# Batching the key products of each head in a hybrid linear-attention layer on eight cores

## The chip, the cores and the metric

The kernel runs on the 8 cores of one Trainium2 chip. Each core computes 64 of the 512 tokens and reads all weights itself. The metric is device time in microseconds (us) of the slowest core. TensorE (PE) multiplies matrices; VectorE (DVE), ScalarE (ACT) and GpSimd (POOL) do the elementwise work; SyncE (SP) issues nearly all transfers.

## The reference

One layer: RMSNorm, one input projection whose columns feed 4 heads of gated linear attention (GLA) and 8 heads of a gated recurrence (HGRN2), a SiLU gate for each, RMS normalisation per head, an output projection, the residual, a last RMSNorm. Cut to its core:

```python
h = rmsnorm(x, norm_w)
gq, gk, gv, gg, glr, hq, hf, hi, hg = split(h @ w_in)
log_a = log_sigmoid(glr @ gla_w_up + gla_b_up) / 16
o_a = head_rmsnorm(attention(gq, gk, gv, log_a)) * silu(gg)         # 4 heads, key 128, value 256
f = lb + (1 - lb) * sigmoid(hf)
o_b = head_rmsnorm(attention(hq, 1 - f, hi, log(f))) * silu(hg)     # 8 heads, key 128, value 128
x = rmsnorm(x + concat(o_a, o_b) @ w_out)
```

`attention` is causal, with a decay that multiplies along time and separately for each key column, so that a score needs the running sum of the logarithms of the decay.

## The kernel before, in words

Each core holds a window of 512 tokens: its own 64 first, then the past in reversed order. Keys and decays are needed for the whole window; queries and gates only for the own 64 ("own products").

**The stream.** `make_stream` lists all pieces of 512 KB in the order of their use, and every engine walks this one list. Piece ("x", i) is a part of the window, transposed; ("C", 7, q) are the GLA keys' weights; ("K", h, 0) and ("K", h, 1) are the two halves of the key weights of HGRN2 head h (4 to 11); ("C", g, q) are eight pieces for each of seven groups of own columns; ("H", i) are the window's rows (the "r pieces"); V and O are value and output weights. Before the change one K piece alternates with three or four C pieces.

**Rooms.** A ring of 9 rooms in SBUF receives the pieces (`make_slots`; `SLOT`, `BEFORE`). SP (L382, L404) issues the pieces strictly in stream order; each waits until the piece that had its room is done with. From the first r piece on (`LATE`), 5 more rooms are there, over the split weights, so these wait until the last key product, K(11,1), is through.

**Key products (L451).** Weights and window are split in two parts, high and low, so that three fast passes give full precision: 24 matmuls of 128x512 a half head. The split of a piece is an ACT copy (L797) and a DVE subtraction (L1024), into three buffers in turn. PE waits for `lo_ok` before each half.

**Own products (L500).** 4 matmuls a piece, straight from the room. A finished group is copied by ACT (L859), transposed on PE (`turn`, L516), scaled by DVE (L1126), and the gates get their logarithms and exponentials.

**The chain of a head.** When both halves of a head are done, DVE reads the logits out of PSUM (`head_keys`, L1078), ACT takes Abs, Exp, Ln (L831 to L833), DVE combines (L1103), ACT takes Exp and Ln (L839, L840), DVE makes running sums (L1083, L1084), ACT makes the keys (L847) and the decay (L853), DVE multiplies them (L1116).

**Scores.** After each group of four heads DVE and ACT prepare six levels of pairs (`pair_args` L1164, `pair_scale` L1180), PE multiplies (`scores`: L578, L587, L592), and DVE and ACT write the result into `mixer`.

**Order.** Steps that are no pieces are hung into the stream by tables of positions (`GLA_POS`, `HG_POS`, `LATE_POS`, `turn_at`, `score_pos`): at position 40.5 a step stands behind the engine's part in piece 40 and ahead of that in piece 41. Each engine runs its list in order, so one late step holds all behind it.

**After the keys.** ACT (L790) and DVE (L1019) split the r pieces into `r_hi` and `r_lo`, in the room of the split window `h`; PE mixes the scores with them (`mix`, L618), then come the value weights (L641) and the output (L684, L691).

**Start.** PE warms up (`warm_up`, L711), while SP fetches the first half of x and ACT's own queue fetches the parameters and two parts of the first weights (L924, L927).

Of the kernel before, what the change touches and what calls it, by code (L numbers as in the profile page):

```python
# [50 lines left out]
WARM = 12, 5  # L51
# [73 lines left out]
GLA_POS = [dict(keys=3, z=6, scan=6, decay=8, scale=9), dict(keys=3, z=7, scan=8, decay=10, scale=11),  # L125
           dict(keys=3, z=9, scan=11.2, decay=12, scale=15.4), dict(keys=3, z=11.9, scan=13, decay=15, scale=17)]
HG_POS = dict(keys=4, log_sig=5, sig=6, log=8, scan=10, decay=11, hg_keys=11, scale=14)
LATE_POS = {4: dict(keys=9.2, log_sig=10, sig=11, log=13, scan=16, decay=17, hg_keys=22, scale=24),
            5: dict(log_sig=9, sig=10, log=12, scan=14, decay=15, hg_keys=16, scale=18),
            6: dict(keys=7, log_sig=8, sig=9, log=10, scan=12, decay=13, hg_keys=14, scale=16),  # L130
            8: dict(hg_keys=15, scale=17),
            10: dict(hg_keys=13, scale=16),
            11: dict(log_sig=7, sig=8, log=10.5, scan=12.5, decay=13.5, hg_keys=13.4, scale=14.5)}
# [10 lines left out]
def turn_at(g):  # L144

    return c_at(g) + (3 if g in (1, 3) else 0)


def pos(h, what):
    if h < GLA_H:  # L150
        return LAST_X + GLA_POS[h][what]
    return k_at(h) + LATE_POS.get(h, HG_POS).get(what, HG_POS[what])

# [29 lines left out]
def hymba_kernel(nc, xs, ws, lrx, wup2, par_d, xo, fn, out):  # L183
    with ExitStack() as ctx:
# [12 lines left out]
        def sem(name):  # L197
# [70 lines left out]
                ("late3", place["keys"] + 4 * PIECE), ("late4", place["cum"]))]  # L268
# [20 lines left out]
        raw_in = [sem(f"raw_in{s}") for s in range(ROOMS)]  # L289
# [56 lines left out]
        def score_pos(g):  # L346

            if g == 0:
                n = LAST_X
                return dict(args=n + 18, exp=n + 19, scale=n + 22, scores=n + 26, own=n + 30, gap=1, step=1)  # L350
            if g == 1:
                n = pos(4 * g + 3, "scan")
                return dict(args=n, exp=n + 1, scale=n + 4, scores=n + 6, own=n + 9, gap=1, step=1)
# [90 lines left out]
        def _(pe):  # L444
# [43 lines left out]
            def own_product(n, g, q):  # L488
# [7 lines left out]
                for kk in range(2):  # L496
                    k = 2 * q + kk
                    for s, rows in enumerate(SIDES):
                        c = kk * 512 + s * 256
                        mm = pe.matmul(c_banks[g % 2][rows, 0:256], h_own[:, k, :], raw[:, r, c:c + 256],  # L500
                                       start=(k == 0), stop=(k == KT - 1))
# [52 lines left out]
            def scores(g):  # L554
# [11 lines left out]
                if g in (0, 2):  # L566
# [155 lines left out]
            for g in range(OWN_GROUPS):  # L722
                at({0: AT[("C", 1, 5)], 5: c_at(6), 6: v_piece(0, 0) + 1}.get(g, turn_at(g) + 6), turn, g)
# [34 lines left out]
        def _(act):  # L758
            step = Steps(act, a_step)

            def split(n):
# [24 lines left out]
                if piece[0] == "H":  # L786
# [3 lines left out]
                    act.activation(r_hi[:, :, c], raw[:, r, :].rearrange("p (j c) -> p j c", j=JT),  # L790
# [6 lines left out]
                act.activation(w_hi[:, w % SPL, c], raw[:, r, c], ACT.Copy).then_inc(hi_ok, 1)  # L797
# [127 lines left out]
            for part in range(2):  # L925
                c = slice(part * 256, (part + 1) * 256)
                act.dma_start(raw[:, 0, c], ws[0][:, c]).then_inc(w_half[part], 16)  # L927
# [10 lines left out]
            at(LAST_X + 1, inverse_rms)  # L938
            at(LAST_X + 5, bounds)
# [9 lines left out]
            for g in range(OWN_GROUPS):  # L949
                at(c_at(g) + 6 if g < OWN_GROUPS - 1 else c_at(g) + 8, copy_own, g)  # L950
                if g in gates:
                    last = g == OWN_GROUPS - 1
                    at(turn_at(g) + (14 if last else 11), gate_log_sig, gates.index(g), g)
                    at(turn_at(g) + (14.5 if last else 12), gate_exp, gates.index(g))
# [34 lines left out]
        def _(dve):  # L989
            step = Steps(dve, v_step)  # L990

            def split(n):
# [24 lines left out]
                if piece[0] == "H":  # L1017
                    c = slice(piece[1] * 256, (piece[1] + 1) * 256)
                    dve.tensor_tensor(r_lo[:, :, c], raw[:, r, :].rearrange("p (j c) -> p j c", j=JT),  # L1019
# [4 lines left out]
                dve.tensor_tensor(w_lo[:, w % SPL, c], raw[:, r, c], w_hi[:, w % SPL, c],  # L1024
# [246 lines left out]
            at(LAST_X + 3.5, rs_columns)  # L1271
            at(LAST_X + 15.3, bounds)
            for h in range(GLA_H):
                at(pos(h, "keys"), head_keys, h)
# [9 lines left out]
            for g in range(OWN_GROUPS):  # L1284
                at(turn_at(g) + (9 if g < OWN_GROUPS - 1 else 14), own_columns, g)
                if g in gate_groups:
                    at(turn_at(g) + 14.3 if g == OWN_GROUPS - 1 else turn_at(g) + 11, gate_log_sig, gate_groups.index(g))
                    at(turn_at(g) + 14.6 if g == OWN_GROUPS - 1 else turn_at(g) + 13, gates, gate_groups.index(g), g)
# [100 lines left out]
```

## Time and profile before

| | us |
|---|---|
| runs of the kernel before, median of 3 | 355.48 |
| lowest and highest of them | 354.63, 412.3 |
| the profiled execution, its own time | 355.22 |
| span of the slowest core in it | 353.5 |
| spans of the eight cores | 351.7 to 353.5 |
| PE busy in the span | 344.1 (97%) |
| DVE, ACT busy | 167.8 (47%), 129.6 (37%) |
| DMA | 86.27 MB, mean 244 GB/s |

All times below are counted from the start of the span of core 7. The execution's own time is 1.7 us over the span. Engines overlap, so busy times don't add up to the span; what counts is which engine the others wait for in a stretch.

### The profile page before, as it was taken

The numbers are of one execution on the slowest core, as the hardware profiler recorded it, in microseconds if no ns is written. First come the engines' busy times: TensorE is split into PE (matmuls) and PEld (weight loads), VectorE is DVE, ScalarE is ACT, GpSimd is POOL, SyncE is SP. The second block draws the span as 40 slices with busy tenths as digits, with TensorE's granted clock in tenths as the row PEclk, the third lists the DMA queues.
The fourth block names the chain that finished last, engine by engine and source line by source line (L and its number), as shares of the span: only waits on it lengthen the run. The fifth ranks groups of instructions, "written<-read, shape, count | busy, mean of one in ns | idle before, by whom it ended". The sixth has DMA issues, their size and how long they took to land.

```text
span 353.5 us, 6025 instructions; the slowest of 8 cores (351.7 to 353.5 us)
## 1 busy us (share of the span) xinstructions
PE 344.1 (97%) x2482; PEld 262.7 (74%) x2482; DVE 167.8 (47%) x319; ACT 129.6 (37%) x201; POOL 27.0 (8%) x64
## 2 busy tenths in 40 slices
PE   7999999999999999999999999999999999999993
PEld 6688888777777877777877769889778886867551
DVE  2789935488482467570563429865313040200112
ACT  2887502566161667360466345433000010001202
POOL 7893001000000000000000000000000000000000
PEclk9999999999999999999999999999999999999998
DMA  6999840299888577788488799999999918689972
GB/s 164 325 319 347 310 130 2 89 248 277 291 208 284 154 231 241 241 240 237 128 234 239 269 289 317 320 343 337 225 346 320 326 61 249 228 248 301 333 249 60
DMA packets 24875, 86.27 MB, mean 244 GB/s; under 512 B 2960, under 2 KB 3344, under 8 KB 24848
## 3 DMA queue, kind: packets, MB, share of 16 engines
q1 hardware_dynamic: 24336, 85.47, 77.6%
q10 hardware_dynamic: 512, 0.42, 0.7%
q8 instruction: 19, 0.31, 0.4%
q14 instruction: 8, 0.07, 0.1%
HBM read 85.35 MB, written 0.52 MB: 243 GB/s over the span
## 4 chain that ended last, share of the span: by engine, by line
PE 93%; DMA 4%; ACT 1%; DVE 1%; ACTq 0%; issue 0%; DVEq 0%
PE kb L451 25%; PE four L618 19%; PE four L641 8%; PE cb L500 6%; PE kb L470 6%; PE tb L500 6%; PE kb L684 4%; PE cb L470 3%; PE tb L470 3%; DMA raw<-ws 2%; PE kb L691 2%; PE four L578 2%; PE four L691 2%; DMA raw<-xs 2%; PE four L523 1%; PE kb L578 1%
## 5 line engine op out<-in xcount | busy, mean ns | idle before, releaser
L451 PE MATMUL kb<-h,w_split 128*128 128x512 f32 x384 | 92.0, 395 | 0.0
L451 PEld LDWEIGHTS kb<-h,w_split 128*128 128x128 f32 x384 | 70.9, 188 | 18.8 <-issue 4.2
L618 PE MATMUL four<-mixer,r_hi 128*128 128x256 f32 (+1 forms) x256 | 63.4, 339 | 0.2 <-DVE r_lo L1019 0.2
L618 PEld LDWEIGHTS four<-mixer,r_hi 128*128 128x128 f32 x256 | 43.5, 190 | 7.7 <-issue 3.0
L618 PE MATMUL four<-mixer,r_lo 128*128 128x256 f32 (+1 forms) x128 | 43.0, 336 | 0.0
L1024 DVE TENSOR_TENSOR w_split<-raw,w_split 128x1024 fp32r<-128x1024 f32 (+1 forms) x24 | 29.0, 1206 | 4.8 <-ACT w_split L797 2.7
L500 PE MATMUL cb<-raw,h_own 128*64 128x256 f32 x256 | 29.7, 382 | 0.0
L797 ACT ACTIVATE w_split<-raw 128x1024 fp32r<-128x1024 f32 (+1 forms) x24 | 24.7, 1031 | 4.6 <-PE tb L470 4.1
L618 PEld LDWEIGHTS four<-mixer,r_lo 128*128 128x128 f32 x128 | 24.3, 190 | 2.5
L500 PEld LDWEIGHTS cb<-raw,h_own 128*64 128x64 f32 x256 | 17.7, 137 | 10.1 <-issue 1.9
L470 PE MATMUL kb<-h,w_split 128*128 128x512 f32 x96 | 24.3, 391 | 0.9 <-ACT w_split L777 0.9
L500 PE MATMUL tb<-raw,h_own 128*64 128x256 f32 x192 | 22.8, 383 | 0.0
L470 PEld LDWEIGHTS kb<-h,w_split 128*128 128x128 f32 x96 | 17.9, 188 | 5.1 <-ACT w_split L777 1.1
L500 PEld LDWEIGHTS tb<-raw,h_own 128*64 128x64 f32 x192 | 13.1, 137 | 8.4 <-issue 2.6
L1223 DVE TENSOR_SCALAR mixed_late<-four,par 128x512 f32<-128x512 f32 x8 | 6.0, 751 | 27.4 <-PE four L618 27.4
L906 ACT ACTIVATE o_out<-four 128x512 f32<-128x512 f32 x2 | 1.2, 598 | 48.4 <-PE four L641 48.4
L684 PE MATMUL kb<-raw,mixed 128*64 128x512 f32 x64 | 14.2, 592 | 0.0
L470 PE MATMUL cb<-h,w_split 128*128 128x512 f32 x48 | 13.3, 391 | 0.3 <-ACT w_split L777 0.3
L470 PE MATMUL tb<-h,w_split 128*128 128x512 f32 x48 | 13.2, 389 | 0.0
L1084 DVE TENSOR_TENSOR_SCAN cum<-scan_ones,t 128x448 f32<-128x448 uint8 x12 | 12.8, 1067 | 0.0
L1009 DVE SCALAR_TENSOR_TENSOR h<-x_raw,par,h 128x512 fp32r<-128x512 f32 x16 | 11.4, 751 | 2.3 <-ACT h L779 2.3
L1116 DVE TENSOR_TENSOR keys<-keys,cum 128x447 f32<-128x447 f32 x12 | 7.4, 622 | 10.7 <-ACT keys L847 9.6
(174 smaller groups left out, 421.5 us busy)
## 6 DMA issues: line engine op xcount, KB each, us to landing
raw<-ws SPq DMA_DIRECT2D x135, 512.0 KB, 8.8
raw<-xs SPq DMA_DIRECT2D x8, 512.0 KB, 9.9
late<-ws SPq DMA_DIRECT2D x8, 512.0 KB, 13.4
x_raw<-xs SPq DMA_DIRECT2D x7, 512.0 KB, 14.2
x_raw<-xs SPq DMA_DIRECT2D x2, 256.0 KB, 6.7
x_res<-xo SPq DMA_DIRECT2D x2, 256.0 KB, 12.7
fnb<-fn SPq DMA_DIRECT2D x2, 256.0 KB, 13.2
out<-y_fin SPq DMA_DIRECT2D x3, 128.0 KB, 2.6
```

The costliest lines, as they stand in the source:

```text
L451: mm = pe.matmul(bank[:, :], a[:, s, cs], b[:, k, :], start=(k == 0 and j == 0), stop=(k == KT - 1 and j == 2))
L470: mm = pe.matmul(k_banks[h][:, :], a[:, s, c:c + P], b[:, k, :], start=(k == 0 and j == 0), stop=(k == KT - 1 and j == 2))
L500: mm = pe.matmul(c_banks[g % 2][rows, 0:256], h_own[:, k, :], raw[:, r, c:c + 256], start=(k == 0), stop=(k == KT - 1))
L578: mm = pe.matmul(to[first:P, :], keys[:, h, j * P + first:(j + 1) * P], q_dec[:, h * OWN:(h + 1) * OWN], start=True, stop=True)
L618: mm = pe.matmul(to, r[:, j, bs], moving, start=(j == 0 and step == 0), stop=(j == JT - 1 and step == 2))
L641: mm = pe.matmul(v_banks[MIX[i][0]][rows, to + low * width:to + (low + 1) * width], mixed_slots[place_of(i)][:, e, h * OWN:(h + 1) * OWN], ...
L684: mm = pe.matmul(kb[0][rows, :], mixed[:, b, :], rooms[r][:, s * 512:(s + 1) * 512], start=(b == 0), stop=(b == 15))
L691: mm = pe.matmul(bank[rows, 0:256], mixed[:, b, :], rooms[r][:, c:c + 256], start=(b == 0), stop=(b == 15))
L797: act.activation(w_hi[:, w % SPL, c], raw[:, r, c], ACT.Copy).then_inc(hi_ok, 1)
L1009: mm = dve.scalar_tensor_tensor(out=h_lo[:, k, :], in0=src, scalar=par[:, k:k + 1], in1=h_hi[:, k, :], op0=ALU.mult, op1=ALU.subtract)
L1024: dve.tensor_tensor(w_lo[:, w % SPL, c], raw[:, r, c], w_hi[:, w % SPL, c], ALU.subtract).then_inc(lo_ok, 1)
L1084: step(dve.tensor_tensor_scan(cum[:, h % 2, 0:PAST], scan_ones[:, :], t2[:, OWN:T], 0.0, ALU.mult, ALU.add))
```

## The change

The stream now takes both halves of a head together, with eight own pieces behind them for heads 4, 5, 6 and 11 and six for the others. The positions of all steps are written anew, in fractions between the first and the second half: DVE and ACT split a head's first half ahead of the logits' chain of the head before, and its second half behind that chain. Two more rooms, `early0` and `early1`, lie over the window's raw data, used from C(2,0) on; the first two r pieces are their last users. The scores of the first group stand among own pieces. At the start, two small weight transfers go from ACT's queue to SP's, and one warm-up matmul is gone.

```diff
-WARM = 12, 5
+WARM = 11, 5
...
-    for i in range(16):
-        s += take((0, 4, 4)[i] if i < 3 else 3) + [("K", GLA_H + i // 2, i % 2)]
-    s += list(cs)
+    for h in range(GLA_H, GLA_H + HG_H):
+        s += [("K", h, 0), ("K", h, 1)] + take(8 if h in (4, 5, 6, 11) else 6)
...
-LATE, LAST_ROOMS = AT[("H", 0)], AT[("V", 1, 4)]
+MORE, LATE, LAST_ROOMS = AT[("C", 2, 0)], AT[("H", 0)], AT[("V", 1, 4)]
...
+        if n == MORE:
+            order = [ROOMS, ROOMS + 1] + order
         if n == LATE:
-            order = list(range(RAW, RAW + EXTRA)) + order
+            order = [ROOMS, ROOMS + 1] + list(range(RAW, RAW + EXTRA)) + [s for s in order if s < ROOMS]
...
-        order.append(s)
+        if s < ROOMS or n < LATE:
+            order.append(s)
...
-HG_POS = dict(keys=4, log_sig=5, sig=6, log=8, scan=10, decay=11, hg_keys=11, scale=14)
+HG_POS = dict(keys=-0.9, log_sig=0.05, sig=0.1, log=0.2, scan=0.3, decay=0.4, hg_keys=0.4, scale=0.5)
...
-    return k_at(h) + LATE_POS.get(h, HG_POS).get(what, HG_POS[what])
+    return k_at(h + 1) - 1 + LATE_POS.get(h, HG_POS).get(what, HG_POS[what])
...
             sp.dma_start(x_raw[:, 0, 0:T], xs[0][:, 0:T]).then_inc(x_half, 16)
+            for part in range(2):
+                c = slice(part * 256, (part + 1) * 256)
+                sp.dma_start(raw[:, 0, c], ws[0][:, c]).then_inc(w_half[part], 16)
             sp.dma_start(x_raw[:, 0, T:], xs[0][:, T:]).then_inc(x_in[0], 16)
...
+                if n == MORE:
+                    sp.wait_ge(g_ok, GLA_H)
...
-                if g in (0, 2):
+                if g in (1, 2):
                     own_part(near)
                     past_part(far).then_inc(score_ps, 1)
...
                 if i == 0:
+                    pe.wait_ge(t_read, 6)
                     pe.wait_ge(a_ok, 2)
-                if i == KT // 2:
-                    pe.wait_ge(t_read, 6)
```

**PE, from the products of the decays (`lr_t`) on.** `kb` with `h,w_split` is a key product, `raw,h_own` an own product, `ident,c_out` a turn. Before:

```order
L550 MATMUL four<-lr_t,wup 128x128 x16
L500 MATMUL cb<-raw,h_own 64x256 x16
L451 MATMUL kb<-h,w_split 128x512 x24
L500 MATMUL cb<-raw,h_own 64x256 x16
L451 MATMUL kb<-h,w_split 128x512 x24
L500 MATMUL tb<-raw,h_own 64x256 x12
L451 MATMUL kb<-h,w_split 128x512 x24
L500 MATMUL tb<-raw,h_own 64x256 x12
L516 MATMUL four<-ident,c_out 128x2x64 x2
L451 MATMUL kb<-h,w_split 128x512 x24
```

With the change:

```order
L571 MATMUL four<-lr_t,wup 128x128 x16
L472 MATMUL kb<-h,w_split 128x512 x24
L521 MATMUL cb<-raw,h_own 64x256 x32
L472 MATMUL kb<-h,w_split 128x512 x24
L537 MATMUL four<-ident,c_out 128x2x64 x2
L472 MATMUL kb<-h,w_split 128x512 x24
L521 MATMUL tb<-raw,h_own 64x256 x12
L599 MATMUL four<-q_dec,keys 64x64 x4
```

The key halves stand in pairs, with at most a turn between them, and the own pieces in one block behind; the first scores (`q_dec,keys`) stand inside such a block.

**DVE, up to the split of the second half of head 6, the last row of each.** Before, the chain of head 4 (its running sums) stands ahead of it:

```order
L1083 SCALAR_TENSOR_TENSOR b_own<-scan_ones,t 128x64
L1084 SCALAR_TENSOR_TENSOR cum<-scan_ones,t 128x448
L1180 TENSOR_TENSOR lk<-keys,ex 128x4x32
L1182 TENSOR_TENSOR ex<-q_t,ex 128x128
L1180 TENSOR_TENSOR lk<-keys,ex 128x8x16
L1182 TENSOR_TENSOR ex<-q_t,ex 128x128
L1024 TENSOR_TENSOR w_split<-raw,w_split 128x1024
```

With the change, rows of the chains of head 4 (the first three) and head 5 (those behind the first split):

```order
L1119 SCALAR_TENSOR_TENSOR logit<-logit,t 128x512
L1099 SCALAR_TENSOR_TENSOR b_own<-scan_ones,t 128x64
L1100 SCALAR_TENSOR_TENSOR cum<-scan_ones,t 128x448
L1040 TENSOR_TENSOR w_split<-raw,w_split 128x1024
L1094 TENSOR_TENSOR logit<-kb,rs_bc 128x512
L1119 SCALAR_TENSOR_TENSOR logit<-logit,t 128x512
L1099 SCALAR_TENSOR_TENSOR b_own<-scan_ones,t 128x64
L1100 SCALAR_TENSOR_TENSOR cum<-scan_ones,t 128x448
L1132 TENSOR_TENSOR keys<-keys,cum 128x447 x2
L1040 TENSOR_TENSOR w_split<-raw,w_split 128x1024
```

The second half of head 6 is split behind the whole chain of head 5, and the first half (the fourth row) behind the sums of head 4.

**SP, from the last own pieces to the r pieces (`xs`).** Before:

```order
L404 DMA raw<-ws 128x1024 [waits lo_ok]
L404 DMA raw<-ws 128x1024 [waits piece_done] x3
L404 DMA raw<-ws 128x1024 [waits lo_ok]
L404 DMA raw<-xs 128x1024 [waits piece_done] x4
L404 DMA raw<-ws 128x1024 [waits piece_done] x2
```

With the change:

```order
L425 DMA early_74<-ws 128x1024 [waits lo_ok]
L425 DMA early_75<-ws 128x1024 [waits piece_done]
L425 DMA raw<-ws 128x1024 [waits piece_done] x4
L425 DMA early_74<-xs 128x1024 [waits piece_done]
L425 DMA early_75<-xs 128x1024 [waits piece_done]
L425 DMA raw<-xs 128x1024 [waits piece_done] x2
```

The first two r pieces moved into the early rooms, whose users before them are the own pieces C(6,2) and C(6,3) (the first two rows); in the kernel before, all four wait for K(11,1).

## Rows read from the trace of the kernel before

**Rows 1.** The page: the chain that ended last, shares by engine.

```profile
PE 93%; DMA 4%; ACT 1%; DVE 1%; ACTq 0%; issue 0%; DVEq 0%
```

**Rows 2.** Busy time in stretches: stretch and length, PE, PEld, DVE, ACT, POOL, clock, DMA.

```profile
59.14:204.75 145.61, 145.61 (x981) 108.27 (x981) 81.38 (x171) 70.77 (x114) 1.38 (x1) 1.00 0.74 222
112.53:117.45 4.92, 4.92 (x90) 4.85 (x86) 0.00 (x0) 0.00 (x0) 0.00 (x0) 1.00 0.95 268
204.75:213.20 8.45, 8.26 (x74) 5.21 (x75) 3.37 (x5) 4.67 (x8) 0.00 (x0) 1.00 0.94 293
213.20:346.00 132.80, 132.79 (x1062) 101.93 (x1064) 43.01 (x84) 21.26 (x34) 0.00 (x0) 1.00 0.88 277
```

**Rows 3.** Timeline of ACT at the start: start, length, line, operation, wait.

```profile
7.35 0.72 ACT L779 ACTIVATE h<-x_raw,par 128x512 fp32r<-128x512 f32 x1 [3.86 <-DMA par<-par_d]
8.91 0.42 ACT L777 ACTIVATE w_split<-raw 128x256 fp32r<-128x256 f32 x1 [0.84 <-DMA raw<-ws]
9.96 0.42 ACT L777 ACTIVATE w_split<-raw 128x256 fp32r<-128x256 f32 x1 [0.64 <-DMA raw<-ws]
```

**Rows 4.** DMA issues of 1.2 to 2.1 us: size, median us to landing.

```profile
raw<-ws ACTq DMA_DIRECT2D x2, 128.0 KB, 7.9
x_raw<-xs SPq DMA_DIRECT2D x1, 256.0 KB, 7.2
```

**Rows 5.** The chain that ended last, in order: start, length, line (count includes weight loads).

```profile
59.14 5.47 PE kb L451 x24
...
65.72 3.60 PE cb L500 x32
69.33 5.71 PE kb L451 x24
...
84.30 2.74 PE tb L500 x24
...
179.00 0.22 PE four L516 x2
```

**Rows 6.** Timeline of DVE from the end of the key products.

```profile
204.75 0.69 DVE L1078 TENSOR_TENSOR logit<-kb,rs_bc 128x512 f32<-128x512 f32 x1 [3.51 <-PE kb L451]
...
207.62 0.69 DVE L1103 SCALAR_TENSOR_TENSOR logit<-logit,t 128x512 f32<-128x512 f32 x1 [1.33 <-ACT t L833]
211.84 1.22 DVE L1019 TENSOR_TENSOR r_lo<-raw,r_hi 128x1024 fp32r<-128x1024 f32 x1 [3.52 <-ACT r_hi L790]
...
217.03 0.28 DVE L1083 TENSOR_TENSOR_SCAN b_own<-scan_ones,t 128x64 f32<-128x64 uint8 x1
...
219.59 0.62 DVE L1116 TENSOR_TENSOR keys<-keys,cum 128x447 f32<-128x447 f32 x1
...
220.72 0.28 DVE L1164 TENSOR_TENSOR ex<-b_own 128x128 f32<-128x128 f32 x1
...
223.41 0.29 DVE L1165 TENSOR_TENSOR ex<-b_own 128x128 f32<-128x128 f32 x1
...
228.59 0.28 DVE L1180 TENSOR_TENSOR lk<-keys,ex 128x128 f32<-128x128 f32 x1
...
231.01 0.42 DVE L1184 TENSOR_TENSOR q_dec<-q_dec,q_t 128x256 f32<-128x256 f32 x1
```

**Rows 7.** Timeline of ACT in the same stretch.

```profile
205.54 0.63 ACT L831 ACTIVATE t<-logit 128x512 f32<-128x512 f32 x1 [3.94 <-DVEq L1079]
...
207.49 0.36 ACT L859 ACTIVATE c_out<-tb 128x256 f32<-128x256 f32 x1
210.75 1.06 ACT L790 ACTIVATE r_hi<-raw 128x1024 fp32r<-128x1024 f32 x1 [2.89 <-DMA raw<-xs]
211.71 0.61 ACT L839 ACTIVATE logit<-logit 128x512 f32<-128x512 f32 x1
212.36 0.81 ACT L840 ACTIVATE t<-logit,lb,oml 128x512 f32<-128x512 f32 x1
...
216.45 0.80 ACT L847 ACTIVATE keys<-logit,oml,noml 128x512 f32<-128x512 f32 x1
218.39 0.58 ACT L853 ACTIVATE cum<-cum 128x447 f32<-128x447 f32 x1 [1.14 <-DVEq L1085]
```

**Rows 8.** DMA issue at 66.78 us, the first after a pause: size, us to landing.

```profile
raw<-ws SPq DMA_DIRECT2D x1, 512.0 KB, 4.0
```

More of the change, by code:

```diff
@@ L144, in turn_at, with own_pos @@
 def turn_at(g):
-    return c_at(g) + (3 if g in (1, 3) else 0)
+    return AT[("K", (5, 6, 7, 9, 10, 11)[g], 0)] if g < OWN_GROUPS - 1 else c_at(g)
 def pos(h, what):
     if h < GLA_H:
-        return LAST_X + GLA_POS[h][what]
-    return k_at(h) + LATE_POS.get(h, HG_POS).get(what, HG_POS[what])
+        return k_at(GLA_H + 1) - 1 + GLA_POS[h][what]
+    if h == GLA_H + HG_H - 1:
+        return k_at(h) + LAST_HEAD[what]
+    return k_at(h + 1) - 1 + LATE_POS.get(h, HG_POS).get(what, HG_POS[what])
+def own_pos(g):
+    if g == OWN_GROUPS - 1:
+        n = c_at(g)
+        return dict(copy=n + 8, read=n + 14, log=n + 14.3, exp=n + 14.5, gate=n + 14.6)
+    n = turn_at(g) + 1
+    if g == 0:
+        return dict(copy=n - 0.29, read=n + 0.05)
+    if g == 5:
+        return dict(copy=n - 0.35, read=n + 2)
+    return dict(copy=n - (0.01 if g == 1 else 0.35), read=n + 3, log=n + 3.5, exp=n + 4, gate=n + 4.5)
 def cut(n):
@@ L267, in hymba_kernel @@
                 ("late2", place["h_own"]),
-                ("late3", place["keys"] + 4 * PIECE), ("late4", place["cum"]))]
+                ("late3", place["keys"] + 4 * PIECE), ("late4", place["cum"]),
+                ("early0", place["mixer"] + 16 * JT * GC), ("early1", place["mixer"] + 16 * JT * GC + 4 * PIECE))]
         kb = [ps("kb0"), ps("kb1")]
@@ L288, in hymba_kernel @@
         w_half = [sem("w_half0"), sem("w_half1")]
-        raw_in = [sem(f"raw_in{s}") for s in range(ROOMS)]
+        raw_in = [sem(f"raw_in{s}") for s in range(ROOMS + 2)]
         a_step, v_step, p_step = sem("a_step"), sem("v_step"), sem("p_step")
@@ L348, in score_pos @@
             if g == 0:
-                n = LAST_X
-                return dict(args=n + 18, exp=n + 19, scale=n + 22, scores=n + 26, own=n + 30, gap=1, step=1)
+                n = k_at(5)
+                return dict(args=n + 0.01, exp=n + 0.012, scale=n + 0.12, scores=n + 3, own=k_at(6) + 0.01, gap=0.02, step=0.004)
             if g == 1:
-                n = pos(4 * g + 3, "scan")
-                return dict(args=n, exp=n + 1, scale=n + 4, scores=n + 6, own=n + 9, gap=1, step=1)
+                n = k_at(8)
+                return dict(args=n + 0.1, exp=n + 0.11, scale=n + 0.3, scores=k_at(9) - 2, own=k_at(9) + 0.05, gap=0.05, step=0.05)
             n = v_last(0)
@@ L499, in own_product @@
                         c = kk * 512 + s * 256
-                        mm = pe.matmul(c_banks[g % 2][rows, 0:256], h_own[:, k, :], raw[:, r, c:c + 256],
+                        mm = pe.matmul(c_banks[g % 2][rows, 0:256], h_own[:, k, :], rooms[r][:, c:c + 256],
                                        start=(k == 0), stop=(k == KT - 1))
@@ L722, in _ @@
             for g in range(OWN_GROUPS):
-                at({0: AT[("C", 1, 5)], 5: c_at(6), 6: v_piece(0, 0) + 1}.get(g, turn_at(g) + 6), turn, g)
+                at(turn_at(g) if g < OWN_GROUPS - 1 else v_piece(0, 0) + 1, turn, g)
             for g in range(3):
@@ L789, in split @@
                     c = slice(piece[1] * 256, (piece[1] + 1) * 256)
[L790 removed]
+                    act.activation(r_hi[:, :, c], rooms[r].rearrange("p (j c) -> p j c", j=JT),
                                    ACT.Copy).then_inc(hi_ok, 1)
@@ L796, in split @@
                 c = slice(0 if w else 512, PIECE)
-                act.activation(w_hi[:, w % SPL, c], raw[:, r, c], ACT.Copy).then_inc(hi_ok, 1)
+                act.activation(w_hi[:, w % SPL, c], rooms[r][:, c], ACT.Copy).then_inc(hi_ok, 1)
             def square(i):
@@ L937, in _ @@
                 at(AT[("C", FIRST, i)] + (2 if i < 3 else 0), square, i)
-            at(LAST_X + 1, inverse_rms)
-            at(LAST_X + 5, bounds)
+            at(LAST_X + 2, inverse_rms)
+            at(LAST_X + 2.5, bounds)
             for h in range(GLA_H):
@@ L949, in _ @@
             for g in range(OWN_GROUPS):
-                at(c_at(g) + 6 if g < OWN_GROUPS - 1 else c_at(g) + 8, copy_own, g)
+                at(own_pos(g)["copy"], copy_own, g)
                 if g in gates:
-                    last = g == OWN_GROUPS - 1
-                    at(turn_at(g) + (14 if last else 11), gate_log_sig, gates.index(g), g)
-                    at(turn_at(g) + (14.5 if last else 12), gate_exp, gates.index(g))
+                    at(own_pos(g)["log"], gate_log_sig, gates.index(g), g)
+                    at(own_pos(g)["exp"], gate_exp, gates.index(g))
             for g in range(3):
@@ L1023, in split @@
                 c = slice(0 if w else 512, PIECE)
-                dve.tensor_tensor(w_lo[:, w % SPL, c], raw[:, r, c], w_hi[:, w % SPL, c],
+                dve.tensor_tensor(w_lo[:, w % SPL, c], rooms[r][:, c], w_hi[:, w % SPL, c],
                                   ALU.subtract).then_inc(lo_ok, 1)
@@ L1270, in _ @@
             at(LAST_X, low_rank_weights)
-            at(LAST_X + 3.5, rs_columns)
-            at(LAST_X + 15.3, bounds)
             for h in range(GLA_H):
-                at(pos(h, "keys"), head_keys, h)
+                at(LAST_X + 2, head_keys, h)
+            at(LAST_X + 2.5, rs_columns)
+            at(LAST_X + 2.6, bounds)
             for h in range(GLA_H):
@@ L1284, in _ @@
             for g in range(OWN_GROUPS):
-                at(turn_at(g) + (9 if g < OWN_GROUPS - 1 else 14), own_columns, g)
+                at(own_pos(g)["read"], own_columns, g)
                 if g in gate_groups:
-                    at(turn_at(g) + 14.3 if g == OWN_GROUPS - 1 else turn_at(g) + 11, gate_log_sig, gate_groups.index(g))
-                    at(turn_at(g) + 14.6 if g == OWN_GROUPS - 1 else turn_at(g) + 13, gates, gate_groups.index(g), g)
+                    at(own_pos(g)["log"], gate_log_sig, gate_groups.index(g))
+                    at(own_pos(g)["gate"], gates, gate_groups.index(g), g)
             for g in range(3):
```

18 lines of the change are left out of this document (6 added, 12 removed).

## Prediction

> **What bounds the kernel now.** I read the chain of waits first. It lies on PE for 93% of the span [rows 1], so the question is where PE waits or works badly. The busy times by stretch answer it: from 59.14 to 204.75 us, in which all HGRN2 keys and own products are made, PE is busy 145.61 of 145.61 us, with DVE at 81 and ACT at 71; the clock stays at 1.00, its upper level of 2.4 GHz [rows 2]. In the 8.45 us to the first mix PE idles 0.2, and in the 132.8 behind that nothing. So no wait is left in the middle, and the change can win there only by making PE's own list shorter. It can lose by every wait that it adds, as nothing is there to absorb one. The rows of the chain then show what PE's list costs [rows 5], and the timelines of DVE and ACT, head 11 alone with little beside it, what a head's chain costs [rows 6, 7].
>
> **The change part by part.**
>
> *Fewer changes between key and own products.* A key half of 24 matmuls takes 5.47 us where none of the own products stands ahead, and 5.71 behind own pieces: 0.24 us for the return. Four own pieces take 3.60, three 2.74, so a piece is 0.86 and the entry 0.16 [rows 5]. Before there are 16 blocks of own pieces, now 8 (the ninth, behind the scores, follows no key product). Eight entries at 0.16 are 1.3 us, and some six returns at 0.24 are 1.4. A turn costs 0.22 behind a key half [rows 5] and stays. Where a turn stood between own pieces and a key half, the return is partly paid by it, so I take 2.6 of the 2.7, with 2.2 and 2.9 as ends. Nothing else is removed in this stretch: the same matmuls run.
>
> *The start.* ACT has the first part of h at 8.07 (7.35 and 0.72), then waits for each of the two weight parts; the second ends at 10.38 (9.96 and 0.42) [rows 3], and PE's first products wait for them. The parts, on ACT's queue, land 7.9 us after issue, beside 256 KB of x on SP's queue with 7.2 [rows 4]. On SP's queue, directly behind the first half of x, they stand ahead of that 256 KB. If 512 KB that now land between about 7.2 and 9.9 keep their rate, the parts are there at 7.9 and 8.6, and ACT ends with them at 9.05, 1.3 us earlier; I take 1.2. The ends are 1.5 (ACT alone limits) and 0 (no earlier landing). The missing warm-up matmul is nothing: it lies in the wait for x. The Trainium skill, page DMA: Bandwidth & Descriptors, section Issuing engines are not separate DMA queues, speaks against this edit: transfers of all issuing engines interleave on the same 16 engines, and another queue saves only issue time. The like times of the two queues in the row agree with that; by it the two parts would be no earlier, and this term 0.
>
> *The second halves.* On DVE and ACT a head's second half is now split behind the whole chain of the head before. In rows 6 and 7 that chain is, from the end of the key product at 204.75: logits and three ACT steps to the combining at 207.62, which ends at 208.31 (3.6 us); two ACT steps from 211.71 to 213.17 (1.46); running sums to the decay, 217.03 to 218.39 (1.36); the decay 0.58; then the split, as long as that of an r piece of the same size, 1.06 on ACT and 1.22 on DVE; with hand-overs and part of the 0.36 of the copy 9.65 us. The split of the first half lies beside the ACT steps, the keys (0.80) beside the sums. PE meanwhile has six own pieces (5.3), the first half (5.71) and a turn (0.22): 11.25. So an ordinary head has 1.6 us to spare, one with eight own pieces 3.3. One place hasn't. From the second half of head 5 on, PE has that half 5.47, three own pieces 2.74, the scores 4.92 [rows 2], five own pieces 4.3, and the first half of head 6 with its turn 5.9: 23.4 us. DVE and ACT have pair arguments 2.98 (220.72 to 223.70), a query scaling of 0.42, the logits of head 4 0.69, pair scaling 2.84 (228.59 to 231.43), with waits 7.5; then the rest of chain 4 (0.69, 1.5, 1.36, 0.58) and the first half's split 2.3: 14.1; then the whole chain 5, 9.65, with two keys steps of 0.80 ahead of the split on ACT: 25.0. The split arrives 1.6 us late if the work starts level, 1.0 if DVE is half a microsecond ahead there; I take 1.2. Heads 7 and 10 start their chain behind mask copies, mixer parts and a gate; I take 0.3 each, between none and the 1.2. Sum 1.8, with 0 and 5 as ends. Behind the late split on DVE stand the next masks or pair steps, for which PE has a block of own pieces as cover.
>
> *The r pieces.* Before, the first r piece is issued when K(11,1) ends at 204.75, lands at 210.75, is split by 213.06 and the mix follows at 213.2 [rows 2, 6, 7]; under it lie nine own pieces and a turn, 8.1 us, so it cost 0.2. Now it goes into a room whose last user is C(6,2), and SP, in order, holds all others behind it. Three own pieces end 2.74 us after K(11,1). The queue is then empty, as the last own pieces were released a head earlier; an issue after a pause landed in 4.0 us [rows 8], one with others in flight in 6.0 (204.75 to 210.75). I take 4.0, as the pause is the same. With 2.45 from landing to mix that is 9.2 us after K(11,1), while eight own pieces cover 7.05: a wait of 2.15 us, ends 1.2 and 4.1. The Trainium skill, same page, section Anatomy of one DMA, puts a transfer at 2.0 us plus its bytes at 436 GB/s, an estimate of 3.2 us here; the row's 4.0 decides. By the page the wait would be 1.35.
>
> *The rest.* Two more rooms give later pieces a longer lead; PE doesn't wait behind the mix [rows 2], so nothing is gained. The moved `t_read` wait and the order of the first scores' parts cost nothing: what they wait for is over two heads old, or on PE itself. The DMA share of 0.74 in the key stretch [rows 2] leaves room for eight own pieces in a row, which the ring holds ready during a pair of halves.
>
> **Sum,** against the execution's own 355.22 us (span 353.5): start -1.2, changes -2.6, the old wait -0.2, second halves +1.8, r pieces +2.15, together -0.05: 355.2. The median shown, 355.48, is 0.3 above. So the gain in PE's list is given back as two new waits.
>
> **The rivals.**
>
> *The covers hold.* Chains are a little faster than summed, no second half is late, the r pieces land early: -1.2 - 2.6 - 0.2 + 1.2 = -2.8, 352.4 us. For it speaks the 1.6 us of spare in an ordinary head; against it the double chain ahead of K(6,1).
>
> *The r pieces are truly ahead,* as the words of the change say, and the mix doesn't wait: 355.2 - 2.15 = 353.0. Against it stands the order of users in the early rooms. 0.1 at most.
>
> *The start isn't helped.* If what is in flight shares the engines whatever its queue and place, as the like times of 7.9 and 7.2 us suggest [rows 4], the parts land beside x as before and ACT ends with them at 10.38: +1.2, 356.4 us. This is what the rule of the Trainium skill, page DMA: Bandwidth & Descriptors, quoted at the start above, would make of the edit.
>
> *The chains decide everywhere: slower.* DVE and ACT run a list in order, and each second half hangs at its end. If hand-overs make the 9.65 us more than 11.25, that is 17% more, PE waits in each of seven heads. At 12.5 us a chain, 30% more, it is 7 times 1.25 in place of the 1.8, +7, and the late starts push the next chain too: 363 us. For it: both engines' chains are strictly serial here and the ordinary spare is one step long; against it: head 11's steps in the rows already hold their hand-overs.
>
> **How the numbers follow.** Forecast 0.6, covers hold 0.19, r pieces ahead 0.07, start not helped 0.08, chains decide 0.06. The forecast's own range is 353.2 to 357.8 from the ends of the second halves and the r pieces. The covers' 352.4 with half a microsecond below it, and half of the way to the slow rival, set the range at 352.0 to 359.0. A measurement can tell about 2%, 7.1 us, from no change: 348.4 to 362.6. Faster than that would need more than all terms at their best ends, 0.02; slower is the last rival, 0.06; within it 0.92.
>
> **What would show it.** In the changed profile the first key product should start about a microsecond earlier; the key stretch should hold key halves of 5.7 and 5.45 us in pairs. PE should wait for the DVE split of the second half of head 6, and less at heads 7 and 10. The largest wait in the middle should be the first mix on the r pieces, near 2 us, with ACT waiting for their transfer. I am wrong on the sum if PE's middle shows under 1 us or over 6 us of waits, on the changes if key and own stretches together aren't 2 to 3 us shorter apart from waits, on the start if the second weight part still ends past 10 us.

## The result and the profile after

The changed kernel takes 360.48 us (median; 359.91 to 361.25) where the kernel before takes 354.63 to 356.85 on the same chip: a ratio of 1.0128, 95% interval [1.0104, 1.0151]. The forecast was 355.2, in a range of 352.0 to 359.0. So it is slower by 3.7 to 5.4 us, and outside the range. All times and ratios leave out slow executions, in which the cores of one die or of both ran at a lower clock (412.3 us once for the kernel before); three experiments have one or two others only, and so no interval.

The profiled execution of the changed kernel took 360.3 us, with a span of 358.6 on core 3, 5.1 more than the 353.5 before. The cores, which lay within 2 us of each other, now lie nearly 6 apart:

```profile
core 2: 353.0 us, clock 0.993
core 3: 358.6 us, clock 0.985
core 4: 358.4 us, clock 0.985
core 5: 352.8 us, clock 0.993
core 6: 352.9 us, clock 0.995
core 7: 358.4 us, clock 0.993
```

The chain of waits that ended last, which was PE for 93% [rows 1], now runs through the other engines' work too:

```profile
PE 73%; DVE 11%; ACT 8%; DMA 4%; issue 3%; DVEq 0%; SPq 0%; ACTq 0%
```

PE's waits on core 3 (total, times, longest). The first is that of the first mix for the r pieces, the second that for the second halves' splits; the last two lie in the start:

```profile
PE four L638 <- DVE r_lo L1035: 3.4, 1, 3.4
PE kb L472 <- DVE w_split L1040: 2.0, 3, 1.1
...
PE kb L491 <- ACT w_split L797: 0.9, 1, 0.9
PE four L731 <- DMA x_raw<-xs: 0.7, 1, 0.7
```

The chain in order of time, around the first wait: own pieces, then the transfer of the first r piece, its split on ACT and DVE, then four mixes of 24 matmuls:

```profile
206.44 2.76 PE cb L521 x24
...
209.22 5.23 DMA early<-xs
...
214.47 1.06 ACT r_hi L810
...
215.56 1.24 DVE r_lo L1035
...
216.93 13.22 PE four L638 x96
```

The transfer is issued 2.76 us after the last key product, as forecast, but lands in 5.23, not 4.0. And the 96 matmuls of the first mixes take 13.2 us. The kernel before, in the same three stretches (key stretch from the first product of head 4; to the first mix; those 96 matmuls), shows 11.67:

```profile
58.90:204.75 145.85, 145.85 (x983) 108.51 (x983) 81.41 (x172) 70.77 (x114) 1.38 (x1) 1.00 0.74 222
204.75:213.21 8.46, 8.26 (x75) 5.21 (x75) 3.38 (x5) 4.68 (x8) 0.00 (x0) 1.00 0.94 292
213.21:224.88 11.67, 11.67 (x96) 11.54 (x96) 10.06 (x22) 6.56 (x10) 0.00 (x0) 1.00 0.99 320
```

After the change, the first two of these and windows of 3 us around the wait (columns as in [rows 2]: after the lengths come busy times, and the last three numbers are clock, DMA share, GB/s):

```profile
59.48:206.48 147.00, 145.01 (x993) 110.40 (x992) 81.72 (x174) 71.49 (x114) 1.38 (x1) 1.00 0.67 219
206.48:216.93 10.45, 7.02 (x64) 4.42 (x65) 2.61 (x3) 5.34 (x7) 0.00 (x0) 1.00 0.50 158
...
213.00:216.00 3.00, 0.50 (x6) 0.04 (x2) 0.44 (x1) 1.06 (x1) 0.00 (x0) 1.00 0.95 350
216.00:219.00 3.00, 2.07 (x13) 2.10 (x14) 2.39 (x3) 2.12 (x2) 0.00 (x0) 0.80 1.01 313
219.00:222.00 3.00, 3.00 (x19) 3.00 (x19) 1.27 (x2) 1.76 (x2) 0.00 (x0) 0.63 0.97 317
222.00:225.00 3.00, 3.00 (x28) 3.00 (x27) 2.85 (x5) 0.58 (x1) 0.00 (x0) 1.00 0.97 276
```

Behind the wait the granted clock falls from 1.00 to a mean of 0.80 and 0.63 in two windows: it goes to 1.2 GHz for part of each. PE gets 19 matmuls done in a window of 3 us that later holds 28. The kernel before has 1.00 there [rows 2].

So the 5.1 us are, from start to end of the slowest cores' spans: the start +0.58 (59.48 against 58.90), the key stretch +1.15 (147.00 against 145.85), from there to the mix +1.99 (10.45 against 8.46), the slow clock +1.5, the rest -0.1.

The clock has a share in the start as well, on core 3 alone of the eight; it goes to 1.2 GHz, a mean of 0.50, in the second of these windows (columns as above):

```profile
8.00:10.00 2.00, 1.08 (x6) 0.74 (x5) 1.12 (x2) 1.01 (x3) 1.74 (x5) 0.89 1.05 424
10.00:12.00 2.00, 2.00 (x6) 1.60 (x5) 1.70 (x4) 1.08 (x2) 1.87 (x3) 0.50 1.03 330
```

PE had just waited 0.7 us for x and 0.9 for the first weights. Core 7, with a span of 358.4, has 1.00 there, and its first product of head 4 stands at 59.12, +0.22.

### The profile page after: what moved, and what is told of

It is laid out like the page before. It is cut to its first block, busy times and chain, and to the rows that moved or that the text cites. A ratio compares the mean times of both kernels' runs of the same rounds, so it can differ in the third digit from the quotient of the medians.

```text
span 358.6 us, 6019 instructions; the slowest of 8 cores (352.8 to 358.6 us)
## 1 busy us (share of the span) xinstructions
PE 344.3 (96%) x2480; PEld 266.5 (74%) x2480; DVE 168.5 (47%) x319; ACT 131.6 (37%) x201; POOL 27.8 (8%) x64
## 4 chain that ended last, share of the span: by engine, by line
PE 73%; DVE 11%; ACT 8%; DMA 4%; issue 3%; DVEq 0%; SPq 0%; ACTq 0%
PE four L638 19%; PE kb L472 14%; PE four L661 8%; PE kb L491 6%; PE kb L704 4%; PE tb L521 3%; PE cb L491 3%; PE tb L491 3%; PE cb L521 2%; DVE cum L1100 2%; DMA raw<-ws 2%; PE kb L711 2%; PE four L711 2%; DMA early<-xs 1%; ACT w_split L817 1%
## 5 line engine op out<-in xcount | busy, mean ns | idle before, releaser
L638 PE MATMUL four<-mixer,r_hi 128*128 128x256 f32 (+1 forms) x256 | 64.8, 345 | 3.4 <-DVE r_lo L1035 3.4
L638 PEld LDWEIGHTS four<-mixer,r_hi 128*128 128x128 f32 x256 | 44.8, 195 | 11.1 <-issue 6.4
L1040 DVE TENSOR_TENSOR w_split<-raw,w_split 128x1024 fp32r<-128x1024 f32 (+1 forms) x23 | 27.6, 1201 | 8.7 <-ACT w_split L817 6.7
L817 ACT ACTIVATE w_split<-raw 128x1024 fp32r<-128x1024 f32 (+1 forms) x23 | 23.7, 1032 | 12.9 <-PE tb L491 8.2
L491 PE MATMUL kb<-h,w_split 128*128 128x512 f32 x96 | 25.2, 402 | 0.9 <-ACT w_split L797 0.9
L521 PE MATMUL cb<-raw,h_own 128*64 128x256 f32 x208 | 23.6, 380 | 0.0
L521 PEld LDWEIGHTS cb<-raw,h_own 128*64 128x64 f32 x208 | 14.7, 137 | 8.1 <-issue 1.1
L521 PE MATMUL tb<-raw,h_own 128*64 128x256 f32 x168 | 19.5, 381 | 0.0
L521 PEld LDWEIGHTS tb<-raw,h_own 128*64 128x64 f32 x168 | 11.7, 137 | 6.5 <-issue 1.1
L799 ACT ACTIVATE h<-x_raw,par 128x512 fp32r<-128x512 f32 x16 | 10.7, 712 | 6.7 <-DMA par<-par_d 4.6
L851 ACT ACTIVATE t<-logit 128x512 f32<-128x512 f32 x8 | 5.0, 631 | 21.7 <-DVEq L1095 21.7
## 6 DMA issues: line engine op xcount, KB each, us to landing
raw<-xs SPq DMA_DIRECT2D x6, 512.0 KB, 13.2
```

The costliest lines, as they stand in the source:

```text
L491: mm = pe.matmul(k_banks[h][:, :], a[:, s, c:c + P], b[:, k, :], start=(k == 0 and j == 0), stop=(k == KT - 1 and j == 2))
L638: mm = pe.matmul(to, r[:, j, bs], moving, start=(j == 0 and step == 0), stop=(j == JT - 1 and step == 2))
L799: mm = act.activation(h_hi[:, k, :], src, ACT.Copy, scale=par[:, k:k + 1])
L817: act.activation(w_hi[:, w % SPL, c], rooms[r][:, c], ACT.Copy).then_inc(hi_ok, 1)
L1040: dve.tensor_tensor(w_lo[:, w % SPL, c], rooms[r][:, c], w_hi[:, w % SPL, c], ALU.subtract).then_inc(lo_ok, 1)
```

## The experiments

Eleven kernels ran. Ratios are to the kernel before, on the same chip (355.6 to 355.8 us), with 95% intervals.

**The old rooms for the r pieces.**

```diff
-            order = [ROOMS, ROOMS + 1] + list(range(RAW, RAW + EXTRA)) + [s for s in order if s < ROOMS]
+            order = list(range(RAW, RAW + EXTRA)) + [s for s in order if s < ROOMS]
```

> One part undone: the first two r pieces go into the rooms over the split weights, as in the kernel before, so they are issued when K(11,1) ends and not behind C(6,2). Theory A (the slowest core loses by the wait of the first mix, 3.4 us, and by the lower clock behind it): the wait falls below 1 us, the clock stays at 1.00 there, the stretch from the first mix to the first value product falls from 13.2 to 11.7 us, and the time falls by 3.5 to 5 us, to about 356. Rival B (the landing of the r pieces is slow for another reason, contention of eight cores that issue together): the wait stays above 2 us and the time above 359.

356.31 us, ratio 1.0020 [1.0003, 1.0036], as theory A had it. The r pieces are again issued when K(11,1) ends. On its slowest core:

```profile
206.45 5.18 DMA raw<-xs
```

```profile
PE kb L472 <- DVE w_split L1040: 2.0, 3, 1.1
...
PE four L638 <- DVE r_lo L1035: 0.6, 1, 0.6
```

The transfer takes as long, but starts 2.76 us earlier, and PE's wait drops from 3.4 to 0.6. On all cores it is 0.5 to 0.8, and the clock behind it stays up: the 96 matmuls take 11.75 us on this core. This part alone, the wait with the clock behind it, accounts for about 4 us of the 360.48.

**Chains behind the second halves' splits.** The steps of a head's chain, but for its reading of the logits, go from ahead of the split of the next head's second half to behind it.

```diff
-HG_POS = dict(keys=-0.9, log_sig=0.05, sig=0.1, log=0.2, scan=0.3, decay=0.4, hg_keys=0.4, scale=0.5)
+HG_POS = dict(keys=-0.9, log_sig=1.05, sig=1.1, log=1.2, scan=1.3, decay=1.4, hg_keys=1.4, scale=1.5)
...
-            5: dict(keys=0, log_sig=0.1, sig=0.2, log=0.3, scan=0.4, decay=0.5, hg_keys=0.6, scale=0.8)}
+            5: dict(keys=0, log_sig=1.1, sig=1.2, log=1.3, scan=1.4, decay=1.5, hg_keys=1.6, scale=1.8)}
...
-                return dict(args=n + 0.1, exp=n + 0.11, scale=n + 0.3, scores=k_at(9) - 2, own=k_at(9) + 0.05, gap=0.05, step=0.05)
+                return dict(args=n + 0.6, exp=n + 0.61, scale=n + 0.8, scores=k_at(9) - 2, own=k_at(9) + 0.05, gap=0.05, step=0.05)
```

> One part changed: the chain of each head from 5 to 10 stands behind the split of the second half of the next head, not ahead of it. Theory A (the 2.0 us of PE waits at the halves of heads 6, 7 and 10 come from that order): these waits go to nearly 0, the key stretch is 2 us shorter on every core, and the time falls by about 2 us. Rival C (DVE and ACT are simply full there): the waits move to the first half of the next head or to the scores, and the time stays within 0.7 us of 360.5.

359.37 us, ratio 1.0109 [1.0091, 1.0128]. This interval overlaps that of the changed kernel, so it is the key stretch that tells: 146.08 in place of 147.00. Three waits became one, 1.74 us at the first half of head 7:

```profile
121.97 1.20 PE L472 MATMUL kb<-h,w_split 128*128 128x512 f32 x4 [1.74 <-DVE w_split L1040]
```

Ahead of that split DVE now has the rest of head 5's chain, the gate of the first gate group and the logits of head 6. So of the 2.7 us that the next run gains, this one has 0.9.

**The same, and that gate behind the chain of head 6.**

```diff
+    if g == 1:
+        m = k_at(7)
+        return dict(copy=n - 0.01, read=n + 3, log=m + 0.55, exp=m + 0.56, gate=m + 0.57)
```

> Chains behind the second halves' splits, as in the run that moved the chains, and the gate of the first gate group, which there stood ahead of the split of head 7's first half, behind the chain of head 6. Theory: the three waits of 2.0 us in the key stretch came from the lists' order alone; with gate and chains behind, PE waits under 0.3 us for any split from K(4,0) to the end of K(11,1), that stretch is 145.0 to 145.2 us (147.0 changed, 146.1 with the chains alone moved), and the time is 2 us under the changed kernel, 358.2 to 358.6, as the wait for the r pieces and the lower clock stay. Rival, work of DVE and ACT as such is too long there: a wait of over 0.8 us comes back at K(7,0), K(8,0) or K(11,0), and the time is 359.3 or more.

357.54 us, ratio 1.0051 [1.0030, 1.0072]. No wait for a split is left in the key stretch, which takes 144.26 us, of which PE is busy 144.26. That is 2.74 less than in the changed kernel, where the list of waits shows 2.0. The timeline says why. The changed kernel at heads 6 and 7 (turn, then second half), and this one (core 0):

```profile
108.07 0.38 PE L537 MATMUL four<-ident,c_out 128*128 128x128 f32 x2
109.53 5.73 PE L472 MATMUL kb<-h,w_split 128*128 128x512 f32 x24 [1.08 <-DVE w_split L1040]
...
127.83 0.38 PE L537 MATMUL four<-ident,c_out 128*128 128x128 f32 x2
128.71 5.74 PE L472 MATMUL kb<-h,w_split 128*128 128x512 f32 x24 [0.49 <-DVE w_split L1040]
```

```profile
106.76 0.38 PE L540 MATMUL four<-ident,c_out 128*128 128x128 f32 x2
106.89 5.74 PE L475 MATMUL kb<-h,w_split 128*128 128x512 f32 x24
...
125.20 0.38 PE L540 MATMUL four<-ident,c_out 128*128 128x128 f32 x2
125.33 5.73 PE L475 MATMUL kb<-h,w_split 128*128 128x512 f32 x24
```

A turn's modelled length is 0.38 us, but the next half starts 0.13 us behind the turn's start if nothing holds it. So from turn to half there are 1.46 and 0.88 us instead of 0.13: waits of 1.33 and 0.75, which the list shows as 1.08 and 0.49. With the third, at head 10 (0.41 listed, 0.67 by the same reckoning), the late splits cost 2.7 us.

**Matmuls in the wait.** Eight matmuls of 128x128 that nothing reads, ahead of the first mix's wait for the r pieces.

```diff
                     pe.wait_ge(a_ok, 2)
+                    for _ in range(8):
+                        pe.matmul(vb[1][:, 0:P], ones[:, :], ones[:, :], start=True, stop=True)
```

> Eight dummy matmuls of 128x128 are added on PE ahead of the first mix, in the wait for the r pieces; all else as in the changed kernel. They take about 2.2 us. Theory A' (the clock falls because PE idles there): on the cores with a wait of over 3 us the clock stays at 1.00 behind it and the mix stretch falls from 13.2 to about 11.7, the time by about 1.5 us to 359. Rival (the clock falls for another cause): the mix stretch stays at 13 us and more, the time at 360.5 or above.

358.60 us, ratio 1.0070 [1.0043, 1.0096]. The clock behind the wait stays up on all cores; here is core 1, the slowest:

```profile
213.00:216.00 3.00, 2.69 (x24) 2.04 (x20) 0.28 (x1) 1.06 (x1) 0.00 (x0) 1.00 1.04 337
216.00:219.00 3.00, 1.91 (x16) 1.94 (x17) 2.10 (x2) 1.39 (x2) 0.00 (x0) 1.00 0.96 284
219.00:222.00 3.00, 3.00 (x28) 3.00 (x27) 2.31 (x5) 1.67 (x2) 0.00 (x0) 1.00 1.03 313
```

The mix starts no earlier (up to 10.9 us behind the keys), but on the two slowest cores the 96 matmuls take 11.74 us, and the kernel gains 1.9 us by the medians, 2.1 by the ratios, whose intervals lie apart: that is the clock's share, beside the wait's. (The 96 matmuls tell the clock on the late cores alone: on the early ones they take up to 13.1 us at 1.00, as PE waits for the second r piece.)

**The r pieces truly ahead.** The two early rooms leave the ring at C(6,0), so the r pieces need not wait for the last own pieces.

```diff
+        if n == AT[("C", 6, 0)]:
+            order = [s for s in order if s < ROOMS]
         if n == LATE:
```

> The two early rooms take no own pieces of the last group, so the first two r pieces are issued during the key products of head 11, ahead of all others. Theory A: the first mix then waits only for the chain of head 11 on ACT and the splits of the r pieces, 0.5 to 1 us, the clock stays at 1.00, and the time is 3.5 to 5.5 us lower than the changed kernel's, about 355.5. If instead the wait was not of the issue but of ACT and DVE, it stays above 2 us.

355.83 us, one execution, without an interval. In the trace, which is of another execution, PE's wait for the first r piece is 0.5 us on core 3, as theory A had it. The question is put again below, with the other two losses undone as well.

**The second r piece held back.** SP waits for the split of the first r piece before it issues anything more.

```diff
+                if n == LATE + 1:
+                    sp.wait_ge(r_ok, 1)
```

> The changed kernel, but SP waits for the split of the first r piece (r_ok at 1) before it issues the second one and all behind. So while any core's first r piece is under way, hardly anything else is. Theory: the first r piece takes 4.9 to 5.4 us on the cores that come late to this place and 3.2 to 3.4 on the early ones because the pieces behind it, of this core and of those ahead of it, share the memory; held back, the time from its issue to the ACT step on it is 3.4 us or less on all eight cores, and PE's first wait for r_lo 1.9 or less. The second r piece then comes late on purpose: some 4 to 5 us more waiting at the next mix, and a time of 363 us or more. Rival, the late cores' longer transfer is their own: 4.9 us or more stays on at least two cores.

363.29 us, one execution; the second piece now comes late. From SP's issue of the first r piece to ACT's step on it, us, worked out from the timelines of the eight cores:

```
core                 0     1     2     3     4     5     6     7
changed, issue at  207.4 206.8 206.2 209.2 208.0 206.2 206.2 208.9
changed              4.0   3.4   3.3   5.2   5.0   3.3   3.2   5.4
held back, issue   206.3 208.1 207.4 207.1 206.1 209.1 206.9 206.6
held back            3.2   3.3   3.7   3.2   3.2   3.3   4.0   3.3
```

In the changed kernel the four cores that issue last wait 4.0 to 5.4 us for the same 512 KB, the four first ones 3.2 to 3.4. Held back, the last core (5) has 3.3, and no core has more than 4.0. So in this execution the 5 us go when the other pieces in flight go. That it is the other cores' pieces more than a core's own is argued: the early cores too issue their next piece 0.9 us behind, and have 3.4 at most. Two cores are over the 3.4 expected, so what holds the pieces is not fully named. The timelines of the cores count from their own starts, so "last" is a reading.

**The old start.** ACT's queue for the two parts, 12 warm-up matmuls; else the changed kernel.

```diff
-WARM = 11, 5
+WARM = 12, 5
...
             act.dma_start(par[:, :], par_d).then_inc(par_in, 16)
+            for part in range(2):
+                c = slice(part * 256, (part + 1) * 256)
+                act.dma_start(raw[:, 0, c], ws[0][:, c]).then_inc(w_half[part], 16)
```

> The start alone as before: the two parts of the first weights on ACT's own queue, 12 warm-up matmuls; all else as changed. Theory: the new start makes the fast cores earlier and the slowest ones later (first key product of head 4 at 56.4 to 59.5 us in the changed kernel, 57.2 to 58.9 before), and the slowest core counts: with the old start that product stands at 58.9 at most on all cores, the clock stays at 1.00 in the first 14 us, and the time is 0.3 to 1 us less than the changed kernel's 360.5 (359.5 to 360.2). Rival, the prediction's own term: the new start is worth 1.2 us, and undone the time is 361.7. Second rival: no difference beyond 0.3 us.

359.36 and 361.04 us in two executions: no difference seen. The first product of head 4 stood at 57.9 to 60.0, so the theory's 58.9 at most was wrong; nor did the clock stay at 1.00 in the first 14 us, as core 4 shows 0.50 from 12 to 14 us.

**The new start on the kernel before.** The same edit the other way, on before.

> The kernel before with the new start alone: the two weight parts on SP's queue behind the first half of x, 11 warm-up matmuls. Prediction's term: 1.2 us less than the kernel before. Theory after the runs so far: the middle core gets 0.8 us earlier, the last one not, so the time is within 0.5 us of the kernel before, and the latest first key product of the stretch (58.9 before) stands at 58.8 to 59.8.

356.05 us, ratio 1.0009 [0.9988, 1.0030]: between 0.4 less and 1.1 us more, not 1.2 less. The first product of head 4 stands at 56.2 to 56.4 us on three cores, and at 59.5 to 60.0 on three. Cores 5 and 3 of the changed kernel show both kinds, on ACT:

```profile
3.83 0.72 ACT L799 ACTIVATE h<-x_raw,par 128x512 fp32r<-128x512 f32 x1 [1.30 <-DMA par<-par_d]
6.32 0.75 ACT L797 ACTIVATE w_split<-raw 128x256 fp32r<-128x256 f32 x2 [1.77 <-DMA raw<-ws]
```

```profile
7.17 0.72 ACT L799 ACTIVATE h<-x_raw,par 128x512 fp32r<-128x512 f32 x1 [4.64 <-DMA par<-par_d]
8.75 0.78 ACT L797 ACTIVATE w_split<-raw 128x256 fp32r<-128x256 f32 x2 [0.85 <-DMA raw<-ws]
```

On core 3 the first half of x and the parameters are there 3.3 us later than on core 5, as late as before [rows 3]; but the parts end at 9.53 us, not 10.38. So the parts do come earlier, on a late core too. Where that gain goes is seen best on core 7, on which ACT starts at 7.38 in the changed kernel and at 7.35 before. There the parts end at 9.44. The 13th product of the first piece, before and after, and then a wait that the kernel before doesn't have:

```profile
13.10 0.62 PE L470 MATMUL kb<-h,w_split 128*128 128x512 f32 x2
```

```profile
12.17 0.62 PE L491 MATMUL kb<-h,w_split 128*128 128x512 f32 x2
...
32.20 3.06 PE L491 MATMUL kb<-h,w_split 128*128 128x512 f32 x12 [0.82 <-DVE w_split L1040]
```

PE is 0.93 us ahead at the first row, and at 32.20 as late as before (32.14). It waits there for a split on DVE, whose list is late by its waits for ACT's copies of x (4.0 us from 8 to 34 us, 2.3 before), and ACT waits for x itself. ACT's waits for x in the first 34 us, before and after:

```profile
ACT h L779 <- DMA x_raw<-xs: 0.4, 1, 0.4
```

```profile
ACT h L799 <- DMA x_raw<-xs: 2.1, 3, 1.3
```

The parts stand ahead of the rest of x on SP's queue now, so what they win, x loses. In this run it is the same: core 5 waits 1.15 us for such a split at 32.62 us. Cores 2 and 6 have the lower clock at the start instead, as core 3 has in the changed kernel.

**All three losses undone.** Old rooms, chains and gate behind, old start; the batches of two halves stay.

> All three losses undone together: r pieces in the rooms that they had before, chains and gate behind the splits, old start; the batches of two halves stay. From the stretches: slowest first key product of head 4 58.9, key stretch 145.1, to the mix 7.5, mix 11.7, rest 128.6, with 1.7 outside the span 353.5 us, 2 us under the kernel before on the same chip (ratio 0.994). Rival, what is taken away in one place comes back in another: 355 or more, no better than before.

353.21 us, ratio 0.9924 [0.9901, 0.9947]: better than both kernels. Its slowest core, in the same three stretches:

```profile
58.78:203.03 144.25, 144.25 (x993) 110.31 (x993) 81.57 (x173) 71.47 (x114) 1.38 (x1) 1.00 0.72 223
203.03:210.50 7.47, 7.02 (x64) 4.43 (x65) 2.61 (x3) 4.89 (x7) 0.00 (x0) 1.00 0.67 195
210.50:222.18 11.68, 11.68 (x96) 11.55 (x97) 9.89 (x21) 6.01 (x9) 0.00 (x0) 1.00 1.00 310
```

From the first product of head 4 to the first mix PE is busy 144.25 + 7.02 = 151.3 us, against 145.85 + 8.26 = 154.1 before: 2.8 us less. That is what the batches are worth.

**The same with the new start.**

> As the run with all three losses undone, but with the new start kept. Theory of the start: 0.3 to 1 us more than with the old start, 353.8 to 354.5, the slowest core's first key product of head 4 at 59.2 or later. Rival, the prediction's term: 1.2 us less, 352.3.

353.38 us, ratio 0.9927 [0.9903, 0.9950]: the new start can't be told from the old, here either.

**The same with the r pieces truly ahead** and the old start.

> As the run with all three losses undone, but with the early rooms kept for the first two r pieces, freed a head earlier. Theory: no gain over the old rooms, as PE's wait for the first r piece is already down to 0.5 us there by the eight own pieces: 353.2 us within 0.4, PE's wait for r_lo 0.5. Rival, an earlier r piece lets the mix start at once: 352.7 or less and no wait.

353.17 us, ratio 0.9928 [0.9905, 0.9951], PE's wait 0.5 us on all cores. The early rooms are worth nothing beyond the old ones: the wait of 0.5 stays when the transfer is long over, as ACT's and DVE's lists (head 11's first steps, then the split) end it.

## Why the prediction was wrong, step by step

*The changes between key and own products: right.* 2.6 us was forecast, with 2.2 and 2.9 as ends; 2.8 is measured, in the kernels without late splits. In the changed kernel alone it can't be read, as the waits are listed too short.

*The second halves: right place, too small.* Heads 6, 7 and 10 wait, as named, and head 6 most. The term was 1.8 us, and 2.7 is measured: 1.3, 0.75 and about 0.7 where 1.2, 0.3 and 0.3 stood. The small two were taken from "none to 1.2" without a sum of their own. The sum for head 6 was loose too: the terms listed give 13.9 and 25.2 us, not 14.1 and 25.0, so a split 1.8 us late and not 1.6, where 1.3 is measured. That the order of the lists costs this, and not the amount of work, is shown by the two runs that moved steps: the waits go when chain and gate stand behind the splits.

*The r pieces: right mechanism, mis-sized.* The step "I take 4.0, as the pause is the same" failed. PE waited 3.4 us, not 2.15, because the transfer took 5.23 and not the 4.0 of [rows 8]. The row was of one core's pause. Here all cores release four pieces at this place; held back behind the first, that one takes 3.2 to 4.0. By the Trainium skill (page DMA: Bandwidth & Descriptors, section Anatomy of one DMA) the prediction had an estimate of 3.2 us. The section's fit is of transfers that GpSimd issues, and these are SP's, but the early cores' 3.2 to 3.4 agree with it. It was the slowest cores that counted, and these had 5.0 to 5.4. The end of the range, 4.1, had been made from an early issue with others in flight, 6.0 us [rows 2, 7], and held the 3.4; the term's value did not.

*The clock: no term at all.* The prediction said that the clock stays at its upper level, from a kernel that never waits in its middle [rows 2], and then added a wait to that kernel. The lower clock behind it cost 1.5 us on the slowest core: 13.2 against 11.7 for the same 96 matmuls. The run with matmuls in the wait, 11.74 on its slowest cores, shows that it was this.

*The start: wrong.* -1.2 us was forecast; no run shows a gain, and the start of the slowest core is 0.58 later in the profiled pair. The step that failed is "ACT ends with them at 9.05, 1.3 us earlier; I take 1.2": what ACT gains at the first weights was counted as a gain of the whole start. Most of ACT's gain came: the parts end at 9.44 and 9.53 us on cores 7 and 3, against 10.38 in the row, and not past 10 us, which the prediction had set as the sign of being wrong here. On core 7 PE is then 0.93 us ahead. But no term stood for the rest of x, which now lands behind the parts: PE loses the 0.93 again to a late split at 32 us. On core 3 the clock took it, as the same products, from the first to the 13th, take 4.45 us there and 3.06 on core 7. The rival, the start isn't helped, was given 0.08. Its outcome is what the runs show, but not for the reason it gave, parts that land beside x as before. The rule that the prediction weighed there (the Trainium skill, page DMA: Bandwidth & Descriptors, section Issuing engines are not separate DMA queues) named the outcome, a term of 0, and the ratio of 1.0009 agrees; that the parts themselves would be no earlier, as the prediction read it, the 9.44 and 9.53 don't bear out.

*The sum.* Start 1.8 off, second halves 0.9, r pieces 1.3, clock 1.5, less 0.2 from the changes and 0.1 from the rest: 5.2 us, the span's 5.1 against the forecast's none. Of the rivals, the start came out as one of them had it; covers hold and chains decide everywhere are out, as PE waits, but at three places only, and r pieces truly ahead was out for the change as it stood. All four misses have one sign, so none made up for another. Two of them, the start and the clock, are what a change sets off further down the list: the prediction priced each edit where it stands.

## What to carry to other kernels

A term that shortens PE's list is safe to add up; a wait put into a list that had none can also cost the clock behind it, and a transfer at the worst core's speed, so give it the longest landing seen, not that of a pause. When a batch moves a split behind a chain, list what stands ahead of every split, not only of the worst: here the moved chains and one moved gate gave back 2.7 us. Before a gain at the start is counted, ask what the transfers moved forward push back, and follow it to the end of the stage on the slowest core.

## What the runs showed of the hardware that was not expected

The clock behind a wait doesn't follow from the wait's length alone. In the changed kernel it fell on cores 0, 3, 4 and 7, which waited 2.2 to 3.6 us. In the run with the old start core 6 waited 2.3 us and its clock fell, while core 4 waited 3.4 and its clock did not. In the run with the gate moved, core 0 waited 3.2 us and its clock fell; core 7 waited 3.1, and its clock did not:

```profile
210.00:213.00 3.00, 0.19 (x1) 0.22 (x2) 1.23 (x1) 1.66 (x2) 0.00 (x0) 1.00 0.92 279
213.00:216.00 3.00, 3.00 (x27) 3.00 (x26) 1.74 (x2) 1.52 (x2) 0.00 (x0) 1.00 1.01 283
```

What decides it stays open. At the start, cores of one run differ by 3.3 us in when the first half of x, 256 KB, and the parameters are there (7.17 against 3.83, above); which cores are late changes from run to run, and no run here names the cause.
